# RWKV inner projections: the gate's last 32 columns as four partial sums side by side, added up by one more product

**Profiler page.** How to read it: one execution, slowest core, us unless ns; L and a number is a source line. 1 busy time by engine, 2 the same in 40 slices (tenths; PEclk the granted TensorE clock), 3 DMA queues, 4 the chain that set the end, 5 groups by cost and what they waited for, 6 DMA issues and landing times.

```text
span 1906.3 us, 46599 instructions
## 1 busy us (share of the span) xinstructions
PE 1823.7 (96%) x18074; PEld 1741.2 (91%) x18074; DVE 1281.6 (67%) x2613; ACT 1033.5 (54%) x2040; POOL 25.4 (1%) x20
## 2 busy tenths in 40 slices
PE   7999989999989999999999999999989988899998
PEld 7999989999989999988889999999977877799998
DVE  6788677778675666587566664666556786657764
ACT  7656646656655555446456554555444854255553
POOL 0110000110000000000000000000000000000000
PEclk9999999999999999999999999999999999989999
DMA  7455555545463655533135555555552320035563
GB/s 248 145 174 171 163 165 178 150 143 161 155 186 113 178 174 176 167 111 101 57 100 165 171 173 175 164 175 170 174 190 89 100 80 4 4 111 178 185 187 121
DMA packets 75965, 278.08 MB, mean 146 GB/s; under 512 B 8496, under 2 KB 9904, under 8 KB 75312
## 3 DMA queue, kind: packets, MB, share of 16 engines
q1 hardware_dynamic: 75824, 276.05, 46.4%
HBM read 274.96 MB, written 1.05 MB: 145 GB/s over the span
## 4 chain that ended last, share of the span: by engine, by line
PE 81%; DVE 11%; ACT 5%; issue 3%; DMA 1%; SPq 0%; DVEq 0%; ACTq 0%
PE psum L414 23%; PE psum L415 22%; PE psum L416 22%; DVE weights_low L379 3%; ACT weights_high L371 2%; PE psum L2901 1%; DMA weight_ring<-weights_in 1%; PE psum L2551 1%; PE psum L1139 1%; PE psum L725 1%; PE psum L2878 1%; PE psum L746 1%; DVE normed L1544 1%; PE psum L2895 1%; DVE arena L1540 0%
## 5 line engine op out<-in xcount | busy, mean ns | idle before, releaser
L379 DVE TENSOR_TENSOR weights_low<-weight_ring,weights_high 128x512 fp32r<-128x512 f32 x984 | 664.3, 693 | 466.5 <-ACT weights_high L371 456.2
L371 ACT ACTIVATE weights_high<-weight_ring 128x512 fp32r<-128x512 f32 x984 | 606.5, 628 | 543.7 <-PE psum L416 542.5
L414 PE MATMUL psum<-ffn_normed_high,weights_high 128*128 128x272 f32 (+1 forms) x1408 | 405.6, 288 | 3.9 <-DVE weights_low L379 2.6
L416 PE MATMUL psum<-ffn_normed_high,weights_low 128*128 128x272 f32 (+1 forms) x1408 | 404.1, 287 | 0.0
L415 PE MATMUL psum<-ffn_normed_low,weights_high 128*128 128x272 f32 (+1 forms) x1408 | 404.0, 287 | 0.0
L414 PE MATMUL psum<-first_normed_high,weights_high 128*128 128x256 f32 x1024 | 297.6, 291 | 10.9 <-DVE first_normed_low L433 7.0
L415 PE MATMUL psum<-first_normed_low,weights_high 128*128 128x256 f32 x1024 | 286.5, 280 | 0.0
L416 PE MATMUL psum<-first_normed_high,weights_low 128*128 128x256 f32 x1024 | 286.4, 280 | 0.0
L414 PEld LDWEIGHTS psum<-ffn_normed_high,weights_high 128*128 128x128 f32 x1408 | 265.4, 188 | 7.1 <-issue 6.9
L416 PEld LDWEIGHTS psum<-ffn_normed_high,weights_low 128*128 128x128 f32 x1408 | 265.3, 188 | 0.0
L415 PEld LDWEIGHTS psum<-ffn_normed_low,weights_high 128*128 128x128 f32 x1408 | 264.8, 188 | 0.1
(11 more groups left out here) (462 smaller groups left out, 3113.9 us busy)
## 6 DMA issues: line engine op xcount, KB each, us to landing
weight_ring<-weights_in SPq DMA_DIRECT2D x507, 512.0 KB, 3.6
arena<-first_in SPq DMA_DIRECT2D x1, 2176.0 KB, 10.3
consts<-const_in SPq DMA_DIRECT2D x1, 1895.0 KB, 7.7
arena<-vec_in SPq DMA_DIRECT2D x1, 1536.0 KB, 10.4
arena<-vec_in SPq DMA_DIRECT2D x1, 1152.0 KB, 5.8
residual<-x_in SPq DMA_DIRECT2D x2, 544.0 KB, 4.9
out<-normed SPq DMA_DIRECT2D x4, 256.0 KB, 2.4
weight_ring<-weights_in SPq DMA_DIRECT2D x2, 256.0 KB, 5.1
```

Source lines behind the costliest of these rows:

```text
L371: nc.scalar.activation(WH[:, n % SPLIT, half], W[:, n % RING, half], ACT.Copy).then_inc(weights_high, 1)
L379: nc.vector.tensor_tensor(WL[:, n % SPLIT, half], W[:, n % RING, half], WH[:, n % SPLIT, half].bitcast(F32), ALU.subtract).then_inc(weight ...
L414: nc.tensor.matmul(psum, WH[:, s, cols], high, start=start, stop=False)
L416: return nc.tensor.matmul(psum, WL[:, s, cols], high, start=False, stop=stop)
```

**Timings so far.**

| what | value |
|---|---|
| median of three runs | 1909.29 us |
| profiled execution, its own time / its span | 1908.07 us / 1906.3 us |
| TensorE busy (PE) | 1823.7 us, 96% |
| VectorE / ScalarE busy | 1281.6 us, 67% / 1033.5 us, 54% |
| granted TensorE clock, mean | 0.986 |
| first matrices (L2551) on the chain of waits | 14.73 us, from 1457.33 us |
| value block 8 starts, second matrices (L2564) start | 1472.06 us, 1475.27 us |
| last low part of the value input (L2665) of two from | 1465.47 us, 1.02 us |
| granted clock, 1430 to 1457 us / 1457 to 1500 us | 0.86 / 1.00 |

**Task.**

```python
def rwkv7_time_mix(h, mu, w_r, w_k, w_v, w0, w1, w2, a0, a1, a2, g1, g2, ...):
    ...
    xr, xw, xk, xv, xa, xg = [h + xx * mu[i] for i in range(6)]
    r = xr @ w_r
    k = xk @ w_k
    v = xv @ w_v
    w_log = -jax.nn.softplus(-(w0 + jnp.tanh(xw @ w1) @ w2)) - 0.5   # w1: 1024 x 64
    a = jax.nn.sigmoid(a0 + (xa @ a1) @ a2)                          # a1: 1024 x 64
    g = jax.nn.sigmoid(xg @ g1) @ g2                                 # g1: 1024 x 160
    ...
    y = rwkv7_recurrence(r_h, decay, k_h, v_h, -kk, kk * a_h)
    ...
```

**Patch.** The eight 32-column products of the gate's first matrix no longer accumulate over all eight chunks. Chunks 0 to 3 and then 4 to 7 go to the partition groups 0, 32, 64 and 96 of bank 5, each group accumulating two chunks. ScalarE copies these 128 rows to SBUF (into the first chunk of `XW`, no longer read). One further product with a 128x32 matrix of four stacked identities adds the four groups up into bank 6; it stands in TensorE's program after value block 8 and ahead of the second matrices. The fourth branch's sigmoid follows it on ScalarE, and the gate's products and the second matrices' use of bank 6 wait for it. The counts of two semaphores grow by one.

```diff
+    ("group_sum", 32)   [in the table of constants, ahead of "eps"]
+    put("group_sum", (p[:, None] % 32 == np.arange(32)[None]).astype(np.float32))
...
@@ -2522,6 +2523,7 @@
 
         IN_BANKS, LORA_BANKS = 3, 5
         LORA = [(XW, 0, 64, 3, 0), (XA_, 64, 64, 3, 64), (XG, 128, 128, 4, 0), (XG, 256, 32, 5, 0)]
+        PARTIAL = XW[:, 0]
         MIXED_LORA, MIXED_V, MIXED_R = KC, 4 * KC, 5 * KC
         DECAY = math.exp(-0.5)
 
@@ -2547,22 +2549,32 @@
                 pe.wait_ge(rs["lora_loaded"], 32)
                 for k in range(KC):
                     pe.wait_ge(rs["mixed"], MIXED_LORA + 3 * (k + 1))
-                    for x, at, width, bank, row in LORA:
-                        mm = nc.tensor.matmul(PS[row:row + width, bank, 0:S2], LI[:, k, at:at + width], x[:, k], start=(k == 0), stop=(k == KC - 1))
+                    for x, at, width, bank, row in LORA[0:3]:
+                        nc.tensor.matmul(PS[row:row + width, bank, 0:S2], LI[:, k, at:at + width], x[:, k], start=(k == 0), stop=(k == KC - 1))
+                    if k % 4 == 3:
+                        for u in range(4):
+                            mm = nc.tensor.matmul(PS[32 * u:32 * u + 32, 5, 0:S2], LI[:, k - 3 + u, 256:288], XG[:, k - 3 + u], start=(k == 3), stop=(k == 7))
                 mm.then_inc(rs["lora_products"], 1)
+
+
+            def lora_rest():
+                pe.wait_ge(rs["lora_act"], 4)
+                nc.tensor.matmul(PS[0:32, 6, 0:S2], const("group_sum"), PARTIAL, start=True, stop=True).then_inc(rs["lora_products"], 1)
 
             def lora_bank(n):
                 before = n - LORA_BANKS
+                if n == 3:
+                    pe.wait_ge(rs["lora_act"], 5)
                 if before >= 0:
                     pe.wait_ge(*((rs["decay_taken"], before + 1) if before < 2 * KC else (rs["gate_taken"], before - 2 * KC + 1)))
                 return PS[:, 3 + n % LORA_BANKS, 0:S2]
 
             def lora_out():
-                pe.wait_ge(rs["lora_act"], 4)
                 for n in range(2 * KC):
                     m, rows = n // 2, slice(64 * (n % 2), 64 * (n % 2) + 64)
                     nc.tensor.matmul(lora_bank(n), LO[rows, 0, m * P:(m + 1) * P], LT[rows, 0], start=True, stop=True)\
                         .then_inc(rs["lora_products"], 1)
+                pe.wait_ge(rs["lora_act"], 5)
                 for m in range(KC):
                     out_ = lora_bank(2 * KC + m)
                     nc.tensor.matmul(out_, LO[:, 1, m * P:(m + 1) * P], LT[:, 1], start=True, stop=False)
@@ -2582,6 +2594,7 @@
                 pe_in_block(pe, i)
             lora_in()
             pe_in_block(pe, KC)
+            lora_rest()
             lora_out()
             for i in range(KC + 1, 3 * KC):
                 pe_in_block(pe, i)
@@ -2608,14 +2621,17 @@
                 nc.scalar.activation(KK[:, i], psum, ACT.Copy, scale=vec("k_k", i, 1)).then_inc(rs["kv_taken"], 1)
             act_parts(act, ("r", 1), XS, RV[1][0], rs["mixed"], MIXED_V)
             act.wait_ge(rs["lora_products"], 1)
-            for (_, _, width, bank, row), slot, func in zip(LORA, (0, 0, 1, 2), (ACT.Tanh, ACT.Copy, ACT.Sigmoid, ACT.Sigmoid)):
+            nc.scalar.activation(PARTIAL, PS[:, 5, 0:S2], ACT.Copy).then_inc(rs["lora_act"], 1)
+            for (_, _, width, bank, row), slot, func in zip(LORA[0:3], (0, 0, 1), (ACT.Tanh, ACT.Copy, ACT.Sigmoid)):
                 nc.scalar.activation(LT[row:row + width, slot], PS[row:row + width, bank, 0:S2], func).then_inc(rs["lora_act"], 1)
+            act.wait_ge(rs["lora_products"], 2)
+            nc.scalar.activation(LT[0:32, 2], PS[0:32, 6, 0:S2], ACT.Sigmoid).then_inc(rs["lora_act"], 1)
             for n in range(2 * KC):
                 if n % 2 == 0:
                     k = n // 2
                     act.wait_ge(rs["mixed"], MIXED_R + k + 1)
                     nc.scalar.activation(RV[2][0][:, k], XS[:, k], ACT.Copy).then_inc(act_high, 1)
-                act.wait_ge(rs["lora_products"], 1 + n + 1)
+                act.wait_ge(rs["lora_products"], 2 + n + 1)
                 nc.scalar.activation((LD, A_)[n % 2][:, n // 2], PS[:, 3 + n % LORA_BANKS, 0:S2], ACT.Sigmoid,
                                      bias=vec(("w0", "a0")[n % 2], n // 2, 1)).then_inc(rs["decay_taken"], 1)
             load_log_exp(act)
@@ -2694,7 +2710,7 @@
             for k in range(KC):
                 dve.wait_ge(rs["decay_taken"], 2 * k + 1)
                 nc.vector.tensor_tensor_scan(AC[:, k], const("restart"), LD[:, k], 0.0, ALU.mult, ALU.add).then_inc(rs["cum"], 1)
-                dve.wait_ge(rs["lora_products"], 1 + 2 * KC + k + 1)
+                dve.wait_ge(rs["lora_products"], 2 + 2 * KC + k + 1)
                 nc.vector.tensor_copy(G_[:, k], PS[:, 3 + (2 * KC + k) % LORA_BANKS, 0:S2]).then_inc(rs["gate_taken"], 1)
             dve_chain.later(nc.vector.memset(RT[:, :, 0:META], 0.0))
             for i in range(KC + 1, 3 * KC):
```

More of the change, by code:

```diff
@@ L89 @@
     ("small_rows", T2), ("delta_rows", 8 * P), ("delta_cols", 8), ("chunk_mask", 2 * len(R_WIDTHS)), ("restart", S2), ("row_scan", S2),
-    ("tri", 2 * TC), ("tri_short", 2 * TC), ("ident_half", TC), ("centre_half", TC), ("gn_eps", 1), ("pairs_half", TC), ("partners_half", (1 + len(LEVELS)) * TC), ("gate_sign", 1), ("eps", 1),
+    ("tri", 2 * TC), ("tri_short", 2 * TC), ("ident_half", TC), ("centre_half", TC), ("gn_eps", 1), ("pairs_half", TC), ("partners_half", (1 + len(LEVELS)) * TC), ("gate_sign", 1), ("group_sum", 32), ("eps", 1),
 ])
```

**Forecast.** TensorE was taken to bound the stage; 3.2 us saved less 0.7 us given back made 2.5 us (0.13%), so 1906.8 us was forecast, between 1905.3 and 1909.3.

**Effect.** About level: a run takes 0.23% less time than it did.

The changed kernel took 1903.05 us (median of 10 runs, 1902.07 to 1906.39), the kernel before 1908.71 us in the same comparison (median of 10, 1905.71 to 1910.71). The ratio is 0.9977, with a 95% interval of 0.9969 to 0.9985: 4.4 us faster, between 2.9 and 5.9 us.

A forecast was written before the change was run, and what follows sets the result against it.

The forecast's parts named there:

- Steps and their price: First matrices of the low-rank branches: eight 0.57 us steps (4.6 us) become two groups, 1.4 us for both; saves 3.2 us.
- Nothing else holds the stage: First matrices: only TensorE bounds; mixed inputs ahead by about chunk 2, value input's low parts end near 1466.5 us.
- What is given back: Ahead of the second matrices: sum product delays first eviction by 0.4 us plus 0.32 us receptance copy, about 0.7 us.
- the rest of the kernel shifts earlier by 2.5 us: Behind the stage: pace to gate evictions and input block 9 unchanged, so all shifts by 3.2 - 0.7 = 2.5 us, 0.13%.
- The rival: First matrices: products in turn, 0.46 us each, cancel the saving; clock falls, 3.8 us: 1913.2 us (slower by over 0.2%: 0.05).

**Why the prediction was wrong.**

**The main cause of the gain: the stage got 2.85 us shorter, because four 32-column products side by side cost about as much as one.** The stage is counted here from the first product of the low-rank branches' first matrices to the start of the sixth of the gate's eight outputs. In each of four traces of the kernel before it took 31.36 or 31.37 us; in both traces of the changed kernel 28.52 or 28.53 us. With the four products put in turn, and the rest as changed, a group took 1.95 us in place of 0.60, the stage took 31.23 us, and the gain shrank from ratio 0.9977 to 0.9990. With the changed kernel held back by longer products of the gate's other columns (31.32 us), the ratio was 0.9994 with 1 inside its interval. The whole gain is 4.4 us; the other 1.5 us are not settled, as said below.

**Steps and their price, right.** The prediction said that the 32-column product costs a step of 0.57 us in each of the eight chunks, that the pair of 64-column products already overlaps, and that four of 32 would too: all held. Its estimate for a group of four, 0.6 to 0.9 us, was right at its lower end, 0.60 us. The value block behind the first matrices began 3.42 us earlier, where 3.2 us were forecast. In figures, a 32-column product in a step of its own costs 0.57 us, in turn with its like 0.49 (1.95 us for four), side by side 0.15. The Trainium skill says in TensorEngine Tiling (Array Packing), § Key Properties, that changing the tiling mode drains TensorE and that different tiles run in parallel. The traces agree on the second, 0.15 against 0.49 us; that the 0.08 us between 0.57 and 0.49 are such a drain, no run here shows.

**Nothing else holds the stage, right.** The mixed inputs were ready in time, and the low parts of the value input ended at 1466.4 us, before the value block began at 1468.55 us, so all 3.42 us reached that block.

**What is given back, right in kind, a little smaller.** The forecast was 0.7 us for the new sum product in front of the second matrices, by its sigmoid and the receptance copy behind it. It measured 0.57 us: 1.34 us from the sum product's load to the first eviction, against 0.77 us from the second matrices' load before. The pace from there was unchanged, 12.7 us from the first eviction to the sixth gate output in both. So the stage gained 2.85 us where 2.5 were forecast.

**The step that failed: "the rest of the kernel shifts earlier by 2.5 us", counted from 1909.29 us, with everything outside the stage put at nothing.** The forecast, 1906.8 us, was 3.7 us too slow. Of these, 0.35 us are the stage and 0.6 us the starting point: 1909.29 us was the median of three runs, that of ten was 1908.71. Another 1.5 us are gain beyond the stage, a term that the prediction did not have. The last 1.3 us are the difference between the two medians' distance, 5.7 us, and the gain by the ratio, 4.4 us. The range had 1.5 us below the forecast for all of it, which is too narrow: ten runs of the kernel before spread over 5.0 us, its medians in three comparisons were 1908.71, 1907.01 and 1907.21 us, and in four traces of it the part ahead of the stage took from 1449.4 to 1453.8 us. The stage's 2.85 us lie at the lower end of the changed kernel's first interval (2.9 us) and just inside its second (2.7 us).

**What these 1.5 us are is not settled.** Scatter alone is a poor account. The changed kernel gained 1.5 us more than its stage in both comparisons, held back 1.1 us more and with the products in turn 1.8 us more; the last had a gain of 0.4 to 3.6 us with 0.14 us from the stage. The last three were timed against the same runs of the kernel before, so they are not independent. The place of the instructions is a candidate: TensorE's loads of the scan took 116.5 to 117.6 us in four traces of the kernel before, and 113.5 to 116.6 us in six traces whose instruction stream has one product more. But the kernel before with that one product added and hidden was timed twice and gained 0.95 us (-0.8 to 2.5) and 0.2 us (-1.5 to 1.9): these intervals hold both nothing and 1.5 us. That kernel also leaves out ScalarE's one instruction more and the 32 columns more in the table of constants, which no run tested alone. The stretch at half clock (1.2 GHz) behind the scan was 10.2 us in two traces of the kernel before and 6.8 us in two others, so no kernel owns it; but it was 6.8 us in all four traces with the changed layout, and whether it is rarer in its long form there is open.

**The rival** of four products in turn plus a clock that falls for as long again (1913.2 us; its terms add up to 1913.1) did not occur. The four ran side by side, and the granted clock from 1457 to 1660 us was 1.00 in the changed kernel as before. With the products in turn, at 0.49 us each where 0.46 were supposed, the stage's net gain was 0.14 us, so that half of the rival's sum was sound; the clock did not fall there either.

**What to carry to other kernels.**

Where narrow products (32 or 64 output columns) of a long contraction stand alone between wider ones, count the step between weight loads, not the columns: here eight steps of 0.57 us became two of 0.60, for one sum product and the wait behind it, 0.57 us net. Put partial sums into different partition groups and keep them together; together but in turn gives only 0.7 of the 3.4 us. Before forecasting an effect of 0.1 or 0.2%, take the scatter from many runs: three runs 1.5 us apart came from a distribution 5 us wide. And do not call the rest of a gain scatter on one comparison: here it came back with the same sign in four.

**What the runs showed of the hardware that was not expected.**

- TensorE has holes of 0.2 to 1.4 us in dense code of the scan ahead of loads where no wait stands, at fixed places of the instruction stream, some 127 weight loads (and as many matmuls) apart. Their lengths change from run to run of one kernel, 3.8 to 6.2 us in all over the scan in four traces. With 32 loads inserted ahead they moved by 32 to 33 loads. The Trainium skill's Advanced Engine Details and Errata, § ISA Cache, gives a cache line of 16 KB or 256 instructions; 127 loads and their matmuls are 254 instructions, so the distance agrees. That a late line is what makes each hole, no run here shows.
- One execution of the same kernel can have 6.8 or 10.2 us at 1.2 GHz behind the scan, worth 1.5 us.
- Sixteen products of 32 columns, each moving 32 columns, fitted into the time in which TensorE waits for ScalarE's evictions, and the stage stayed at 31.36 us.
